# A streamed two-block network on eight cores: another order of late weight buffers, attention's projection moved ahead, and two moves on VectorE

## The chip, the cores and the metric

The kernel runs on one Trainium2 chip as one program on all 8 cores. A core has TensorE (PE in the profile; PEld is its weight load), VectorE (DVE), ScalarE (ACT), GpSimd (POOL) and SyncE (SP), which here issues most of the weight transfers. The metric is the device time of the slowest core, in microseconds (us); lower is better. Each execution is reported with its time and with the span of every core, from its first to its last instruction.

## The reference

One sequence of 512 tokens by 1024 features in float32 goes through two blocks.

The first block has two layers: a convolution mixer (gated input projection, a depthwise convolution of width 31, layer norm, gate, output projection), then a pooling mixer (window means of 2, 4, 8 and 16 tokens, a grouped product, gate, output projection). Each is preceded by an RMS norm with a shift and a scale, and added to the input with a gate; shift, scale and gate come from a small vector `c` times `w_mod`.

The second block, cut to what matters:

```python
hmix = modulate(rmsnorm(x, g_norm1), shift1, scale1)
sb_q, sb_k, sb_v, r_q, r_k, r_v, r_g, br = split(hmix @ w_in)
o_sb  = stick_breaking_attention(sb_q, sb_k, sb_v)        # 16 heads of 64
o_ret = retention(rotary(r_q), rotary(r_k) / 16, r_v)     # 4 heads, 256 by 512
o_ret = silu(r_g) * head_rmsnorm(o_ret)
g_sb, g_ret = split(sigmoid(br + b_branch))
merged = g_sb * (o_sb @ w_proj_sb) + g_ret * (o_ret @ w_proj_ret)
x = x + gate1 * (merged @ w_out)
hffn = modulate(rmsnorm(x, g_norm2), shift2, scale2)
x = x + gate2 * ((silu(a) * u) @ w_ffn_out)               # a, u = hffn @ w_ffn_in
return rmsnorm(x, g_final)
```

## The kernel before

**Stages.** Every core computes the first block for all 512 tokens (features on partitions, `x_sb`, `h_hi`, `h_lo`). In the second block each core keeps 64 tokens of its own; only the attention's keys and values (`sk`, `sv`) and the retention's keys (`rk`) are computed for all tokens.

**Weights.** They are streamed from HBM as 123 tiles, numbered `n` = 0 to 122 in order of use (`w_stream[n]`), 1 MB each (two near the end 0.5 MB). There are two kinds. A wide tile (all of the first block, and `sk`, `sv`, `rk`) is split: ScalarE rounds it to `w_hi`, VectorE subtracts to get `w_lo`, and TensorE does three products a block (`three`, L629 to L631). A part tile is used as it landed, in plain float32: an item such as `rg 2` or `psb 0` is two part tiles of four blocks, with 16 matmuls each (`own_item`, L1000). Behind it ScalarE copies the result (`y_copy`), TensorE turns it (`turn`, L975, issued behind the matmuls of the next item) and VectorE takes it.

**Order.** `plan()` writes the second block's order out by hand; every engine walks through the list and does its part of each entry. The kinds: `sq`, `sk`, `sv` the attention's projections, four groups of `scores`, `after`, `attend`; `br` the gates; `rq`, `rk`, `rv`, `rg` the retention's projections; `ret_scores`, `turn_h`, `mix_h` the retention itself (`mix` = tokens mixed by the decayed scores, then `rv` projects it); `head_squares` and `head_norm` its norm; `psb` the attention's output projection, `pret` the retention's, `out`, `ff` and `ffo` the rest. `("late", n)` has VectorE add n chunks of the modulation's weights into `mod_acc` (L1711), `late_sum` (L781) sums it on TensorE, `split` makes a wide tile's parts (L1477 and L2010). `("drain",)` turns and takes what is pending.

**Buffers.** A landed tile lies in one of 17 slots (`raw_at`). Slots 0 and 1 exist from the start, 2 to 6 from the start of the second block. Slots 7 to 10 lie over the buffers of the split weights: 7 and 9 over `w_hi` and `w_lo` of the first buffer, 8 and 10 over those of the second. Slots 11 to 14 lie over `h_hi` and `h_lo`, 15 and 16 over tables and sums. A late slot joins the round at the tile that `SLOT_OPENS` names, and its first load waits for what `slot_opens` names: all of `rk 3` done for 7 to 10, all of `turn_h` for 11 to 14, the decayed scores for 15, the last `mix_h` for 16. Every other load waits until the tile last in its slot is used up: a part tile when its matmuls are done, a wide tile when its `w_lo` is. SP issues the loads strictly in order (`load`, L582), so one that waits holds all behind it.

In the order of before, `rk 2` is tile 59, `rg 2` 60 and 61, `rk 3` 62, `rg 3` 63 and 64, `rv 0` to `rv 3` 65 to 72, `psb 0` 73 and 74, `psb 1` 75 and 76, `pret` 77 to 84, `out` 85 to 88, `ff` 89 to 110, `ffo` 111 to 122.

**Start.** The first norm's gain comes in four quarters: TensorE sums four chunks (L758), VectorE copies the sum (`mod_copy`, L1807), TensorE spreads it (`mod_turn`, L792 and L795), VectorE makes the norm's input. Between them VectorE subtracts the low parts of the first two tiles by halves (`first_lo`, `second_lo`, L1802).

Of the kernel before, what the change touches and what calls it, by code (L numbers as in the profile page):

```python
# [72 lines left out]

def plan():

    items = [("sk", 0), ("pick_h",), ("split", 2), ("late", 2), ("sv", 0), ("late_sum", 3), ("sq", 0), ("late_turn", 9), ("sq", 1), ("scores", 0), ("late", 3)]
    fill = [("br", 0), ("br", 1), ("br", 2), ("br", 3), ("rg", 0), ("rg", 1)]
    for g in range(GROUPS - 1):
        items += [("split", 2 * g + 3), ("late", (3, 3, 2)[g]), ("sk", g + 1)]
        items += [("late_sum", 5), ("after", g), ("late_turn", 11)] if g == 2 else [("after", g)]  # L80
        items += [fill[2 * g], ("attend", g), ("split", 2 * g + 4), ("late", (2, 3, 0)[g]), ("sv", g + 1), fill[2 * g + 1]]
        items += [("late_sum", 4), ("scores", g + 1), ("late_turn", 10)] if g == 0 else [("scores", g + 1)]
    items += [("rope",), ("gain2",), ("split", 9), ("rk", 0), ("after", 3), ("rq", 0), ("attend", 3), ("gates", "br")]
    items += [("split", 10), ("rk", 1), ("rq", 1), ("ret_scores", 0), ("split", 11), ("rk", 2), ("rg", 2), ("ret_scores", 1)]
    items += [("rk", 3), ("rg", 3), ("ret_scores", 2), ("turn_h", 0), ("ret_scores", 3), ("turn_h", 1), ("mix_h", 0), ("turn_h", 2),
              ("mix_h", 1), ("turn_h", 3), ("mix_h", 2), ("mix_h", 3)]
    items += [("rv", 0), ("gates", "rg"), ("rv", 1), ("head_squares", 0), ("rv", 2), ("head_squares", 1), ("head_norm", 0),
              ("rv", 3), ("head_squares", 2), ("head_norm", 1), ("psb", 0), ("head_squares", 3), ("head_norm", 2),
              ("psb", 1), ("head_norm", 3)]
    items += [("pret", u, i) for i in range(2) for u in range(2)] + [("drain",)]  # L90
    items += [("out", 0), ("out", 1), ("drain",), ("norm2",)]
    items += [("ff", j) for j in range(FFB // 2)]
    items += [("ffo", u, i) for i in range(3) for u in range(2)] + [("drain",), ("final",)]
    return items


PLAN = plan()
TILES = [(item, part) for item in PLAN if item[0] not in STEPS for part in range(1 if item[0] in WIDE else 2)]
N_TILES = N_SB + len(TILES)
TILE_NO = {item: N_SB + i for i, (item, part) in enumerate(TILES) if part == 0}  # L100
# [58 lines left out]
def after_tile(item):  # L159

    return TILE_NO[item] + (0 if item[0] in WIDE else 1)


SLOT_OPENS = {after_tile(("rk", 3)) + 8: (7, 8, 9, 10), after_tile(("rg", 3)) + 13: (15, 11, 12, 13, 14),
              after_tile(("rg", 3)) + 18: (16,)}
RAW_SLOT = [n % 2 for n in range(N_SB + 2)]
_order = list(FIRST_SLOTS)
for _n in range(N_SB + 2, N_TILES):
    _order = list(SLOT_OPENS.get(_n, ())) + _order
    RAW_SLOT.append(_order[0])  # L170
# [93 lines left out]
def build_program(nc, w_stream, mod_stream, x_in, cols_in, const_in, rope_in, own_in, decay_in, out):  # L264
    with ExitStack() as ctx:
        base = 16512

        def place(name, at, n, dt):

            assert at + 4 * n <= 229344 - base, (name, at + 4 * n)  # L270
            return nc.alloc_sbuf_tensor_at(name, [P, n], dt, offset=base + at)

        def blocks(t, w):
            return t[:, :].rearrange("p (b w) -> p b w", w=w)

        def sem(name):
            return ctx.enter_context(nc.semaphore(name))
# [46 lines left out]
        sq = blocks(place("sq", v1 + 40 * K, 2048, F32), T)  # L324
# [30 lines left out]
        rg = blocks(place("rg", var + 20 * K, 2 * KB * OWN, F32), OWN)  # L355
        osb = blocks(place("osb", var + 24 * K, KB * OWN, F32), OWN)
        rq = place("rq", var + 26 * K, 2 * RET_HEADS * OWN, F32)[:, :].rearrange("p (h c t) -> p h c t", h=RET_HEADS, c=2)
# [18 lines left out]
        rk = [blocks(place(f"rk_{i}", v1 + 4 * K * i, 2 * T, F32), T) for i in range(2)]  # L376
# [39 lines left out]
        tile_done = sem("tile_done")  # L416
# [49 lines left out]
        def mod_col(r, part, k):  # L466

            return 24 * r + 8 * part + k
# [35 lines left out]
        def set_ps(n):  # L504

            return at_ps[:, 3, TILE_W:TILE_W + 4 * n].rearrange("p (s h i) -> p s h i", s=2, h=2)

        def set_cols(t, first, n):

            if first < FIRST_GROUPS:  # L510
                return t[:, 0:16].rearrange("p (h k) -> p k h", h=2)[:, 2 * first:2 * first + 2, :].unsqueeze(3)
            return t[:, 4 * first:4 * (first + n)].rearrange("p (i h s) -> p s h i", h=2, s=2)
# [24 lines left out]
                engine.wait_ge(tile_done, n + 1)  # L537

        slot_opens = {2: (h_lo_ready, 8 * 4), 3: (h_lo_ready, 8 * 5), 4: (h_lo_ready, 8 * 5), 5: (x_picked, N_CORES), 6: (x_picked, N_CORES)}
        slot_opens |= {i: (tile_done, TILE_NO[("rk", 3)] + 1) for i in range(7, 11)}  # L540
        slot_opens |= {i: (hk_turned, KB) for i in range(11, 15)}
        slot_opens |= {15: (s_decayed, RET_HEADS), 16: (mix_done, KB // 2)}

# [1087 lines left out]
        def _(dve):  # L1631
# [26 lines left out]
            def root_there(u):  # L1658
                dve.wait_ge(rs_ready, u + 1)

            def norm(u, ks=range(KB)):

                idx = NORM_NO[u]
                r, part = SHIFT[u]

                def lows(k):
                    dve.wait_ge(h_hi_ready, 8 * FILL[u] + k + 1)
                    c = mod_col(r, part, k)
                    nc.vector.scalar_tensor_tensor(h_lo[:, k, :], sa[:, k % 4, :], mods[:, c:c + 1],
                                                   h_hi[:, k, :].bitcast(F32), ALU.add, ALU.subtract).then_inc(h_lo_ready, 1)  # L1670

                for k in ks:
                    if k >= 4:
                        dve.wait_ge(h_lo_ready, 8 * FILL[u] + k - 3)
                    nc.vector.scalar_tensor_tensor(sa[:, k % 4, :], x_sb[:, k, :], gp[:, k:k + 1], rs[:, :], ALU.mult,
                                                   ALU.mult).then_inc(t_ready, 1)
                    if k > ks[0]:
                        lows(k - 1)
                lows(ks[-1])
# [115 lines left out]
            def first_lo(n):  # L1795

                dve.wait_ge(first_w_hi, n + 1)
                nc.vector.tensor_tensor(w_lo[:, n, 0:4], w_raw[:, n, 0:4], w_hi[:, n, 0:4].bitcast(F32), ALU.subtract).then_inc(first_w_lo, 1)

            def second_lo(n, tile):  # L1800
                dve.wait_ge(w_hi_done, tile + 1)
                nc.vector.tensor_tensor(w_lo[:, n, 4:8], w_raw[:, n, 4:8], w_hi[:, n, 4:8].bitcast(F32), ALU.subtract).then_inc(w_lo_done, 1)  # L1802

            first_lo(0)
            for q in range(FIRST_GROUPS):
                dve.wait_ge(mod_read, MOD_CHUNKS * (q + 1))
                nc.vector.tensor_copy(mod_copy[:, :], at_ps[:, 3, 0:TILE_W]).then_inc(mod_copied, 1)  # L1807
                if q == 1:
                    first_lo(1)
                dve.wait_ge(mod_summed, q + 1)  # L1810
                nc.vector.tensor_copy(set_cols(mods, q, 1), set_ps(1)).then_inc(mods_ready, 1)
                dve.wait_ge(mods_ready, q + 1)
                c, gc = mod_col(0, 1, 2 * q), COLS["norm_g"] + 2 * q
                nc.vector.scalar_tensor_tensor(gp[:, 2 * q:2 * q + 2], mods[:, c:c + 2], 1.0, cols[:, gc:gc + 2],
                                               ALU.add, ALU.mult).then_inc(gp_ready, 1)
                dve.wait_ge(gp_ready, q + 1)
                if q == 0:
                    root_there(0)
                norm(0, range(2 * q, 2 * q + 2))
                if q in (1, 2):  # L1820
                    second_lo(q - 1, q - 1)

            def convolve(j, t0, t1):

# [298 lines left out]
            for item in PLAN:  # L2123
# [10 lines left out]
                else:  # L2134
# [23 lines left out]
                    elif kind == "turn_h":  # L2158
                        q = item[1]
# [4 lines left out]
                    elif kind in ("norm2", "final"):  # L2164
                        i = ("norm2", "final").index(kind)
# [122 lines left out]
```

## Time and profile before

| | us |
|---|---|
| median of 3 runs | 863.83 (863.02 to 877.45) |
| the profiled execution | 861.06 |
| its span, core 4, the slowest | 859.3 |
| spans of the 8 cores | 849.9 to 859.3 |

| engine, core 4 | busy us | share |
|---|---|---|
| TensorE, matmuls | 797.2 | 93% |
| TensorE, weight loads | 597.0 | 69% |
| VectorE | 466.6 | 54% |
| ScalarE | 264.4 | 31% |

The core moves 192.57 MB at a mean of 224 GB/s. The page cuts the span into 40 slices of 21.5 us; busy shares are digits in tenths. The chain that ended last is followed from the last instruction back to what released each step. "Idle before" is the time an engine stood still ahead of an instruction, with what ended it in brackets.

### The profile page before, as it was taken

Reading aid. Unit: us, or ns where it says so; the run is one execution under the profiler, and the core shown is the slowest. Engines: PE = TensorE matmul, PEld = TensorE weight load, DVE = VectorE, ACT = ScalarE, POOL = GpSimd, SP = SyncE. Lnnn points to the kernel's source line nnn. Section 1 sums busy time; section 2 is a strip of 40 time slices with the busy share of each in tenths; the row PEclk is TensorE's granted clock in tenths of the full one; section 3 lists DMA queues with packets and bytes.
Section 4 is the critical chain, followed back from the end, with each engine's and each line's share of the span. In section 5 each row is a group of like instructions: output and inputs, shape, how many; then the busy total and the mean of one; then the engine's idle time right before and its main releaser. Section 6 shows DMA issues by size and latency. Waiting matters only on the chain.

```text
span 859.3 us, 11506 instructions; the slowest of 8 cores (849.9 to 859.3 us)
## 1 busy us (share of the span) xinstructions
PE 797.2 (93%) x4854; PEld 597.0 (69%) x4854; DVE 466.6 (54%) x680; ACT 264.4 (31%) x374; POOL 34.2 (4%) x64
## 2 busy tenths in 40 slices
PE   4899999999999999999999799999999999987666
PEld 1476666566678888787898588888877876654433
DVE  1449999999687789857767272632433202110001
ACT  4226323422562643225253143222230033021101
POOL 0000000001001000110100010100000000000000
PEclk9989999999999999999999999999999999989999
DMA  9979877964416334662554779654556629999994
GB/s 242 304 277 273 236 225 240 293 185 111 172 49 228 115 148 151 203 244 88 194 199 177 263 242 346 220 199 148 197 193 240 234 108 319 346 341 344 329 346 200
DMA packets 34610, 192.57 MB, mean 224 GB/s; under 512 B 3840, under 2 KB 4096, under 8 KB 18176
## 3 DMA queue, kind: packets, MB, share of 16 engines
q1 hardware_dynamic: 25920, 155.93, 52.1%
q0 software_dynamic: 8208, 34.61, 13.7%
q10 hardware_dynamic: 432, 1.31, 0.4%
q8 instruction: 38, 0.62, 0.3%
q14 instruction: 12, 0.10, 0.1%
HBM read 182.13 MB, written 0.26 MB: 212 GB/s over the span
## 4 chain that ended last, share of the span: by engine, by line
PE 69%; DMA 16%; DVE 7%; ACT 4%; issue 2%; SPq 1%; DVEq 0%; ACTq 0%
DMA w_raw<-w_stream 14%; PE ps L1000 11%; PE ps L629 10%; PE ps L631 10%; PE ps L630 10%; PE ps L672 7%; PE ps L679 4%; PE at_ps L889 3%; PE at_ps L758 2%; DMA y_sb<-mod_stream 2%; PE at_ps L1134 2%; DVE mod_acc L1711 1%; PE at_ps L1069 1%; ACT w_hi L1232 1%; DVE h_lo L1763 1%
## 5 line engine op out<-in xcount | busy, mean ns | idle before, releaser
L629 PE MATMUL ps<-h_hi,w_hi 128*128 128x512 f32 (+1 forms) x416 | 160.4, 386 | 4.4 <-DVE h_lo L1763 2.9
L630 PE MATMUL ps<-h_lo,w_hi 128*128 128x512 f32 (+1 forms) x416 | 154.8, 372 | 0.0
L631 PE MATMUL ps<-h_hi,w_lo 128*128 128x512 f32 (+1 forms) x416 | 154.8, 372 | 0.0
L1836 DVE SCALAR_TENSOR_TENSOR y_sb<-ypad,cols,y_sb 128x512 f32<-128x512 f32 x208 | 138.2, 745 | 0.0
L1000 PE MATMUL ps<-w_raw,h_own 128*64 128x256 f32 x736 | 90.3, 397 | 15.3 <-DMA w_raw<-w_stream 13.3
L629 PEld LDWEIGHTS ps<-h_hi,w_hi 128*128 128x128 f32 x416 | 79.1, 190 | 24.4 <-issue 7.7
L631 PEld LDWEIGHTS ps<-h_hi,w_lo 128*128 128x128 f32 x416 | 79.1, 190 | 13.9
L630 PEld LDWEIGHTS ps<-h_lo,w_hi 128*128 128x128 f32 x416 | 79.2, 190 | 12.9 <-issue 0.5
L1000 PEld LDWEIGHTS ps<-w_raw,h_own 128*64 128x64 f32 x736 | 54.4, 142 | 45.6 <-DMA w_raw<-w_stream 10.4
L1498 ACT ACTIVATE y_copy<-ps 128x256 f32<-128x256 f32 x35 | 13.4, 383 | 201.4 <-PE ps L1000 201.4
L1232 ACT ACTIVATE w_hi<-w_raw 128x2048 fp32r<-128x2048 f32 x28 | 53.5, 1910 | 39.4 <-PE ps L631 39.4
L1711 DVE SCALAR_TENSOR_TENSOR mod_acc<-mod_chunk,c_silu,mod_acc 128x1024 f32<-128x1024 f32 x42 | 53.9, 1283 | 9.5 <-DMA mod_chunk<-mod_stream 7.0
L1636 DVE TENSOR_TENSOR w_lo<-w_raw,w_hi 128x2048 fp32r<-128x2048 f32 x19 | 43.5, 2289 | 21.3 <-ACT w_hi L1232 21.3
L672 PE MATMUL ps<-h_hi,w_hi 128*128 128x512 f32 x128 | 53.9, 421 | 0.0
L672 PE MATMUL ps<-h_lo,w_hi 128*128 128x512 f32 x128 | 50.2, 392 | 0.0
L2010 DVE TENSOR_TENSOR w_lo<-w_raw,w_hi 128x2048 fp32r<-128x2048 f32 x10 | 22.9, 2288 | 29.7 <-ACT w_hi L1477 29.5
L623 POOL DMA_DIRECT2D mod_chunk<-mod_stream x48 | 25.7, 550 | 323.2 <-DVE mod_acc L1711 168.5
L2100 DVE TENSOR_TENSOR f_own<-at_ps,f_silu 128x128 f32<-128x128 f32 x11 | 3.2, 291 | 64.9 <-ACT f_silu L1508 64.9
L629 PE MATMUL ps<-w_hi,h_hi 128*128 128x256 f32 x128 | 36.7, 286 | 0.3 <-ACT w_hi L1477 0.3
L630 PE MATMUL ps<-w_lo,h_hi 128*128 128x256 f32 x128 | 36.2, 283 | 0.0
L631 PE MATMUL ps<-w_hi,h_lo 128*128 128x256 f32 x128 | 36.2, 283 | 0.0
L679 PE MATMUL ps<-h_hi,w_lo 128*128 128x512 f32 x128 | 32.4, 396 | 0.0
(249 smaller groups left out, 1202.1 us busy)
## 6 DMA issues: line engine op xcount, KB each, us to landing
w_raw<-w_stream SPq DMA_DIRECT2D x119, 1024.0 KB, 9.1
mod_chunk<-mod_stream POOLq DMA_DIRECT2D x48, 512.0 KB, 5.9
mod_chunk<-mod_stream SPq DMA_DIRECT2D x20, 512.0 KB, 5.6
w_lo<-w_raw POOLq DMA_DIRECT2D x9, 1024.0 KB, 10.7
early_chunk<-mod_stream SPq DMA_DIRECT2D x12, 512.0 KB, 5.5
y_sb<-mod_stream SPq DMA_DIRECT2D x8, 512.0 KB, 14.1
gs_sb<-mod_stream SPq DMA_DIRECT2D x8, 512.0 KB, 18.3
w_raw<-w_stream SPq DMA_DIRECT2D x6, 512.0 KB, 19.7
```

What stands on the lines that cost most here:

```text
L623: pool.dma_start(mod_chunk[:, slot], mod_stream[c // MOD_CHUNKS, c % MOD_CHUNKS]).then_inc(late_in[slot], 16)
L629: nc.tensor.matmul(out_ap, a_hi, b_hi, start=start, stop=False, skip_group_check=True)
L630: nc.tensor.matmul(out_ap, a_hi, b_lo, start=False, stop=False, skip_group_check=True)
L631: last = nc.tensor.matmul(out_ap, a_lo, b_hi, start=False, stop=stop, skip_group_check=True)
L672: nc.tensor.matmul(ps[:, bank, m, :], w_hi[:, slot, k, c], part[:, k, :], start=k == 0 and part is h_hi, stop=False, skip_group_check=True)
L679: last = nc.tensor.matmul(ps[:, bank, m, :], w_lo[:, slot, k, c], h_hi[:, k, :], start=False, stop=k == KB - 1, skip_group_check=True)
L889: last = nc.tensor.matmul(at_ps[:, 1 + m, :], diag[:, diag_at[j % 2] + PE_TAPS[j] * m + i, :], ypad[:, m, t:t + T], start=(i == 0), stop=( ...
L1000: last = nc.tensor.matmul(own_ps[bank][r, :], src[:, src0 + k, :], raw_own[raw_slot(n)][:, kk, TILE_W * ab:TILE_W * ab + TILE_W], start=fi ...
L1232: nc.scalar.activation(w_hi[:, slot], w_raw[:, slot], ACT.Copy).then_inc(w_hi_done, 1)
L1636: nc.vector.tensor_tensor(w_lo[:, slot], w_raw[:, slot], w_hi[:, slot].bitcast(F32), ALU.subtract).then_inc(w_lo_done, 1)
L1711: nc.vector.scalar_tensor_tensor(mod_acc[:, :], chunk, c2_silu[:, kb:kb + 1], mod_acc[:, :], ALU.mult, ALU.add).then_inc(late_step, 1)
L1836: nc.vector.scalar_tensor_tensor(y_sb[:, k, :], src[:, t:t + T], cols[:, w + t:w + t + 1], y_sb[:, k, :], ALU.mult, ALU.add).then_inc(conv ...
```

## The change

Four places of the plan and of the buffer table, and one on VectorE:

- `late 2` stands ahead of `split 2` at the start of the second block.
- `psb 0` moves from behind the head norms to behind `rk 2`, `psb 1` to behind `rk 3`; between the last head norms stand now a `drain` and the first `pret` item.
- Slots 8 and 10 open once `rk 2` is done, 7 and 9 once `rk 3` is done; slots 8 and 10 join the round at tile 67, 7 and 9 at 74, 15 and 11 to 14 at 80, 16 at 85.
- At the start, `second_lo` of the first tile moves from behind the second quarter's norm to behind the third quarter's `mod_copy`.

With this `psb 0` is tiles 60 and 61, `rg 2` 62 and 63, `rk 3` 64, `psb 1` 65 and 66, `rg 3` 67 and 68, `rv` 69 to 76; `pret` and all behind it keep their numbers.

```diff
-    items = [("sk", 0), ("pick_h",), ("split", 2), ("late", 2), ("sv", 0), ("late_sum", 3), ...
+    items = [("sk", 0), ("pick_h",), ("late", 2), ("split", 2), ("sv", 0), ("late_sum", 3), ...
-    items += [("split", 10), ("rk", 1), ("rq", 1), ("ret_scores", 0), ("split", 11), ("rk", 2), ("rg", 2), ("ret_scores", 1)]
-    items += [("rk", 3), ("rg", 3), ("ret_scores", 2), ("turn_h", 0), ...
+    items += [("split", 10), ("rk", 1), ("rq", 1), ("ret_scores", 0), ("split", 11), ("rk", 2), ("psb", 0), ("rg", 2), ("ret_scores", 1)]
+    items += [("rk", 3), ("psb", 1), ("rg", 3), ("ret_scores", 2), ("turn_h", 0), ...
-              ("rv", 3), ("head_squares", 2), ("head_norm", 1), ("psb", 0), ("head_squares", 3), ("head_norm", 2),
-              ("psb", 1), ("head_norm", 3)]
-    items += [("pret", u, i) for i in range(2) for u in range(2)] + [("drain",)]
+              ("rv", 3), ("head_squares", 2), ("head_norm", 1), ("drain",), ("head_squares", 3), ("head_norm", 2),
+              ("pret", 0, 0), ("head_norm", 3), ("pret", 1, 0), ("pret", 0, 1), ("pret", 1, 1), ("drain",)]
...
-SLOT_OPENS = {after_tile(("rk", 3)) + 8: (7, 8, 9, 10), after_tile(("rg", 3)) + 13: (15, 11, 12, 13, 14),
-              after_tile(("rg", 3)) + 18: (16,)}
+SLOT_OPENS = {after_tile(("rk", 2)) + 8: (8, 10), after_tile(("rk", 3)) + 10: (7, 9), after_tile(("rg", 3)) + 12: (15, 11, 12, 13, 14),
+              after_tile(("rg", 3)) + 17: (16,)}
...
-        slot_opens |= {i: (tile_done, TILE_NO[("rk", 3)] + 1) for i in range(7, 11)}
+        slot_opens |= {i: (tile_done, TILE_NO[("rk", 2 + i % 2)] + 1) for i in range(7, 11)}
...
                 nc.vector.tensor_copy(mod_copy[:, :], at_ps[:, 3, 0:TILE_W]).then_inc(mod_copied, 1)
                 if q == 1:
                     first_lo(1)
+                elif q == 2:
+                    second_lo(0, 0)
                 dve.wait_ge(mod_summed, q + 1)
...
                 norm(0, range(2 * q, 2 * q + 2))
-                if q in (1, 2):
-                    second_lo(q - 1, q - 1)
+                if q == 2:
+                    second_lo(1, 1)
```

## Rows read from the trace of the kernel before

**Rows 1.** The cores: span and mean granted clock.
```profile
core 4: 859.3 us, clock 0.986
...
core 6: 857.1 us, clock 0.984
```

**Rows 2.** Chain that ended last (start, us, what); then TensorE's waits, 780 to 852 us.
```profile
819.37 28.58 DMA w_raw<-w_stream
...
850.80 0.38 PE at_ps L975 x2
...
PE ps L1000 <- DMA w_raw<-w_stream: 20.8, 22, 1.3
```

**Rows 3.** Stretches, core 4: length, busy by engine, granted clock, DMA share, GB/s.
```profile
655.50:711.00 55.50, 54.20 (x367) 43.36 (x365) 12.58 (x22) 10.29 (x16) 0.00 (x0) 1.00 0.54 198
...
657.00:668.00 11.00, 11.00 (x69) 8.83 (x66) 2.94 (x6) 0.38 (x1) 0.00 (x0) 1.00 0.76 287
...
693.00:704.00 11.00, 10.22 (x62) 8.22 (x62) 0.69 (x1) 1.92 (x4) 0.00 (x0) 1.00 0.00 0
...
711.00:738.00 27.00, 27.00 (x240) 18.36 (x238) 5.52 (x13) 4.79 (x16) 0.00 (x0) 1.00 0.99 328
738.00:845.00 107.00, 81.58 (x654) 50.51 (x652) 8.88 (x25) 11.24 (x31) 0.00 (x0) 0.97 1.00 346
```

**Rows 4.** SP's waits, 640 to 760 us; loads issued at 657.3 and 672 to 676.
```profile
SPq L582 <- PE ps L1000: 91.5, 20, 28.0
...
DMA to landing us min/median/max: 4.7/4.7/4.7
...
DMA to landing us min/median/max: 5.9/12.9/17.3
```

**Rows 5.** The chain from 692 to 715 us.
```profile
692.50 1.73 PE at_ps L1117 x16
...
702.21 3.60 PE ps L1000 x32
705.81 0.37 PE at_ps L975 x2
...
714.12 0.84 PE at_ps L1146 x8
```

**Rows 6.** TensorE in order of time, with the idle time ahead.
```profile
655.30 3.67 PE L1000 MATMUL ps<-w_raw,h_own 128*64 128x256 f32 x32
...
672.05 3.67 PE L1000 MATMUL ps<-w_raw,h_own 128*64 128x256 f32 x32
...
758.64 3.68 PE L1000 MATMUL ps<-w_raw,h_own 128*64 128x256 f32 x16 [2.04 <-DVE h_own L2020]
```

**Rows 7.** Loads issued from 710.5 to 711 us.
```profile
DMA to landing us min/median/max: 27.8/28.6/29.4
```

**Rows 8.** The start: VectorE, TensorE, one stretch of core 4, one of core 6.
```profile
42.23 1.23 DVE L1802 TENSOR_TENSOR w_lo<-w_raw,w_hi 128x1024 fp32r<-128x1024 f32 x1 [5.12 <-ACT w_hi L1358]
...
43.84 0.39 PE L792 MATMUL at_ps<-cols,eye_r 128*128 128x4 f32 x2 [1.96 <-DVE mod_copy L1807]
...
44.00:50.00 6.00, 6.00 (x18) 4.69 (x18) 4.29 (x7) 1.38 (x2) 0.00 (x0) 0.51 0.98 350
...
42.00:44.00 2.00, 2.00 (x13) 1.68 (x13) 1.06 (x3) 1.06 (x1) 0.00 (x0) 1.00 1.02 392
```

**Rows 9.** TensorE's waits from 60 to 460 us, the longest of six.
```profile
PE ps L629 <- DVE h_lo L1763: 2.9, 4, 1.2
```

**Rows 10.** Around `mod_acc`: VectorE, the chain, core 6's wait.
```profile
474.89 2.29 DVE L2010 TENSOR_TENSOR w_lo<-w_raw,w_hi 128x2048 fp32r<-128x2048 f32 x1 [6.59 <-ACT w_hi L1477]
477.10 2.67 DVE L1711 SCALAR_TENSOR_TENSOR mod_acc<-mod_chunk,c_silu,mod_acc 128x1024 f32<-128x1024 f32 x2
...
480.46 5.29 PE ps L1000 x32
...
PE at_ps L781 <- DVE mod_acc L1711: 4.0, 1, 4.0
```

More of the change, by code:

```diff
@@ L74, in plan @@
 def plan():
-    items = [("sk", 0), ("pick_h",), ("split", 2), ("late", 2), ("sv", 0), ("late_sum", 3), ("sq", 0), ("late_turn", 9), ("sq", 1), ("scores", 0), ("late", 3)]
+    items = [("sk", 0), ("pick_h",), ("late", 2), ("split", 2), ("sv", 0), ("late_sum", 3), ("sq", 0), ("late_turn", 9), ("sq", 1), ("scores", 0), ("late", 3)]
     fill = [("br", 0), ("br", 1), ("br", 2), ("br", 3), ("rg", 0), ("rg", 1)]
@@ L83, in plan @@
     items += [("rope",), ("gain2",), ("split", 9), ("rk", 0), ("after", 3), ("rq", 0), ("attend", 3), ("gates", "br")]
-    items += [("split", 10), ("rk", 1), ("rq", 1), ("ret_scores", 0), ("split", 11), ("rk", 2), ("rg", 2), ("ret_scores", 1)]
-    items += [("rk", 3), ("rg", 3), ("ret_scores", 2), ("turn_h", 0), ("ret_scores", 3), ("turn_h", 1), ("mix_h", 0), ("turn_h", 2),
+    items += [("split", 10), ("rk", 1), ("rq", 1), ("ret_scores", 0), ("split", 11), ("rk", 2), ("psb", 0), ("rg", 2), ("ret_scores", 1)]
+    items += [("rk", 3), ("psb", 1), ("rg", 3), ("ret_scores", 2), ("turn_h", 0), ("ret_scores", 3), ("turn_h", 1), ("mix_h", 0), ("turn_h", 2),
               ("mix_h", 1), ("turn_h", 3), ("mix_h", 2), ("mix_h", 3)]
     items += [("rv", 0), ("gates", "rg"), ("rv", 1), ("head_squares", 0), ("rv", 2), ("head_squares", 1), ("head_norm", 0),
-              ("rv", 3), ("head_squares", 2), ("head_norm", 1), ("psb", 0), ("head_squares", 3), ("head_norm", 2),
-              ("psb", 1), ("head_norm", 3)]
-    items += [("pret", u, i) for i in range(2) for u in range(2)] + [("drain",)]
+              ("rv", 3), ("head_squares", 2), ("head_norm", 1), ("drain",), ("head_squares", 3), ("head_norm", 2),
+              ("pret", 0, 0), ("head_norm", 3), ("pret", 1, 0), ("pret", 0, 1), ("pret", 1, 1), ("drain",)]
     items += [("out", 0), ("out", 1), ("drain",), ("norm2",)]
```

## The prediction

> **What bounds the kernel now.** I read the views from the whole to the part. The cores first: the slowest is core 4 with 859.3 us, core 6 has 857.1 us [rows 1]. The program takes 861.06 us in this execution, so 1.8 us lie around the span; the median of the runs, 863.83 us, is 2.8 us above it.
>
> Then the chain that ended last. From 750 us on it runs through transfers of `w_raw`: one piece ends at 847.95 us and releases the last matmuls, which end at 850.80 us, and 8.5 us of final norm and store follow [rows 2]. So the end is the landing of the last weight tile plus about 10 us. TensorE waits for such tiles 22 times from 780 us on, 20.8 us in all [rows 2].
>
> Then the DMA share by stretches [rows 3]. From 738 us to 845 us it is 1.00 at 346 GB/s. Ahead of that the queue is often empty: from 693 to 704 us its share is 0.00, and over the 55.5 us from 655.5 to 711 us it is 0.54, all with TensorE at work. Since every later tile comes at a fixed rate, each us of stream started earlier is a us of the end. SP's waits name the cause: it stands up to 28.0 us behind matmuls of L1000, which must free a buffer [rows 4]. That one is tile 76, `psb 1`'s second half: its slot 6 was last used by tile 65, the first of `rv 0`, which TensorE reaches at 702.21 us [rows 5]. Tiles 70 to 75 have been issued between 672 and 676 us, landed 5.9 to 17.3 us later [rows 4], and then comes nothing till 704.
>
> **What the change does to the loads.** I number tiles as the code does (`n` of `load(n)`), and write the slot table out by its own rule. A part tile takes TensorE 1.8 us, an item of two 3.60 us, the turn behind it 0.37 us [rows 5]. With `psb 0` behind `rk 2` and `psb 1` behind `rk 3`, `rk 3` becomes tile 64 and later items move by two tiles. Tiles 67 and 68 (`rg 3`) go to slots 8 and 10, which open once `rk 2` is done; 74 and 75 to slots 7 and 9, open once `rk 3` is done; 80 waits for the four decayed scores, 81 to 84 for the last `turn_h`, 85 for the last `mix_h`; the rest follow freed tiles.
>
> TensorE's times for the new order, first with nothing gained ahead of it: `rk 2` ends where the item behind it starts now, 655.3 us [rows 6]. `psb 0` to 658.9, `rg 2` to 662.5, turn, `ret_scores 1` and `rk 3` to 676.0 (from 659.0 to 672.05 now [rows 6], 13.1 us, and the turn's 0.4), `psb 1` to 679.6, `rg 3` to 683.2. What follows has its present length: the two items with their turns, 7.9 us, make the last `turn_h` end at 702.2 us instead of 694.23, and `mix_h 3` at 710.1 instead of 702.2 us [rows 5].
>
> Hence the issues: 67 and 68 at 655.5, 69 and 70 at 657 and 659, 71 to 73 by 663, 74 and 75 at 676.0, 76 to 79 by 683.2, 80 at about 690.5, 81 to 84 at 702.2, 85 at 710.2 us. A tile issued to an empty queue lands after 4.7 to 5.9 us [rows 4]; I take 5.3. A tile of 1.049 MB at 342 GB/s, the mean of the two stretches from 711 to 845 us [rows 3], takes 3.06 us. So 67 lands at 660.8, 80 at 700.6; the queue does not run dry at 74, for 73 lands at 679.2 and 74 was asked for 3 us before. It does at 81: asked for at 702.2, landed at 707.5 instead of 703.7, a stall of 3.8 us. Then 85 lands at 719.8 us. Now tile 85 lands at 740.1 us (issued at 710.7, 29.4 us to landing [rows 7]). **The stream is 20 us ahead.** The shares say the same: from 655.5 to 711 us the present queue is empty for 55.5 x (1 - 0.54) = 25.5 us [rows 3]; the new one for 2.2 us at its start and 3.8 us at 81, so 19.5 us less.
>
> Does it stay ahead? From 85 on a tile needs the one 16 or 17 before it used up. Tile 94, due to land at 747.3, needs the first tile of `pret 0`, done at about 732; 102 needs 85, done by 750, and lands at 772. No stop.
>
> What hides is TensorE's own order. The two items moved cost it nothing net: 7.9 us come earlier and go later. Behind `rv 3` the items that covered the head norms are gone; L1146's four groups of 0.84 us [rows 5] stay, but `head_norm 2` now waits for ScalarE's squares and `pret 0` for VectorE's gating. As five or six short steps in a row, each of some 0.4 us like the turn's [rows 5], I put that at 2 us, bounds 0 and 6. It is paid off the path: the landed tiles are ahead of TensorE there. The first feed-forward item starts at 760.6 instead of 758.6 us, its 16 matmuls in 3.68 us at half clock [rows 6]; at 3.97 us an item TensorE would be through at about 828 us. The last tile lands at 849.2 - 20 = 829, TensorE done at 830.8. So the DMA still ends last, but only by about 3 us.
>
> **VectorE's two moves at the start.** TensorE waits 2.0 us for `mod_copy` at 43.84 us, and that copy stands behind `second_lo` (L1802), which waited for a landing at 41.1 us [rows 8]. With the copy ahead of it the mod sum's copy is ready near 40.8 us, so the wait goes, 2.0 us. The granted clock behind that idle stretch is 0.51, 1.2 GHz, for 6 us [rows 8], and twelve matmuls at 0.43 us take 2.4 us more than at the other level. If TensorE is not idle, this may go too. What is late next are the chunks that land at 46 and 49 us. I take 3.5 us of the 4.4; bounds 0 (on core 6 TensorE is busy all through 42 to 44 us at clock 1.00 [rows 8]) and 4.6. `second_lo 1` keeps its place. From 60 to 460 us TensorE waits 7.4 us for other engines and never for a DMA [rows 9], so the shift carries through.
>
> **`late` ahead of `split 2`.** At 479.82 us TensorE has waited 3.3 us for `mod_acc`; VectorE had sat 6.6 us for the `w_hi` of `split 2`, then took 2.3 us for it and 2.7 us for the two late steps [rows 10]. The order swapped, the late steps run from 468.3 us and the sum can start at 476.5. What is behind the wait now, `w_lo` of `sk 1`, is wanted at 488 us only. The item behind the idle stretch takes 5.29 us where others take 3.60 [rows 5, 10]. 3.3 + 1.7 = 5.0 us; I take 4.5, bounds 1 and 5.5 (the two chunks that GpSimd may now fetch among tiles 35 to 37 delay these by up to 3 us, with 8 us of room).
>
> TensorE's 8.0 us shift every free buffer, and so the stream, once more. **Sum**: 859.3 - 20 - 8.0 = 831.3 us. Core 6 has no start gain but the same 4.0 us wait for `mod_acc` [rows 10]: 857.1 - 20 - 5 = 832. With 1.8 us around the span 833.5, in the terms of the median up to 836; I say **834.5 us**.
>
> One rule speaks to the rate. In the short bursts of 657 to 668 us a share of 0.76 moved 287 GB/s, 378 GB/s at full share; in the long stream it is 346 [rows 3]. The Trainium skill, HBM Reference, Specifications (TRN2), says that two cores of a pair share a domain, about 358 GB/s each, and that one alone measures about 425. By the burst's rate 80 lands 4 us earlier and the stall at 81 eats it; by the shared rate the sum stands as it is.
>
> **The rivals.**
> 1. The start's gain is lost: the clock stays at 1.2 GHz there, or the chunks take the wait's place. The core that ends last then shifts by 3 to 4 us: 839 us. For it: core 6 shows no such wait. Against it: two levels seen right behind the idle stretch.
> 2. The stream is thinner: tiles at 3.20 us (the 328 GB/s of 711 to 738 us [rows 3]) instead of 3.06, 54 x 0.14 = 7.6 us, or one more gap: 842 us.
> 3. TensorE becomes the bound: the head norms cost 6 us and more, the clock falls after them. Only 3 us of cover are there, so another 10 us late ends at 847 to 850 us. Against it: the feed-forward's items wait for nothing else now.
> 4. Other side: all cores now stream from 650 us and the rate itself falls. From 3.57 us a tile, 294 GB/s, the lead of 28 us over 54 tiles is gone. At the 287 GB/s of the early bursts, gaps included [rows 3], it is 3.65 us and the time 868 us, slower. Against it: the tail already holds 346 GB/s with all cores streaming.
> That the order does not do what it says (slots reopened late) would be 2 with more gaps.
>
> **How the numbers follow.** A measurement here tells about 2% from no change, 17.3 us: below 846.6 us is faster. Forecast 0.52, rival 1 0.18, rival 2 0.14: together 0.84 faster. Rival 3 0.11 and part of 4, 0.02: same, 0.13. Rival 4 below 274 GB/s: 0.03 slower. The range, 8 in 10: the low end has all gains (20 + 3.8 if the stall at 81 doesn't come, 4.6 and 5.5), 859.3 - 33.9 = 825.4 us and 1.8 around it, rounded down to 825 us. The high end takes in rivals 1 and 2 and the edge of 3: 847 us.
>
> **What would show it.** The DMA share near 1.00 from some 650 us on, with one gap of 2 to 4 us near 695 us; tile 85 landed at about 712 us; SP's longest wait for L1000 under 12 us; TensorE's wait for `mod_copy` and for `mod_acc` gone and its clock 1.00 behind both places; waits for tiles only behind 790 us. Wrong it would be if the share has gaps of over 5 us behind 650 us, if L1000 waits for ScalarE or VectorE behind 750 us, or if rate per tile is above 3.2 us.

## The result, and the profile after

The kernel after took 856.92 us in the median of 6 runs (839.2 to 945.25), the kernel before 863.42 us (861.52 to 881.76, 6 runs). In four of the six runs after and two of the six before one die had a clearly lower granted clock than the other, and the ratio leaves such runs out; it is **0.974, interval 0.9718 to 0.9763**. That is 22.4 us of 863.4, faster; 28.9 us had been forecast. The profiled execution took 839.2 us, its slowest core 837.2 us, 2.0 us lie around it. The prediction's span was 831.3 us.

The cores (span, mean granted clock). The slowest is now core 1, and the spread over all eight is 3.9 us where it was 9.4 us; core 4, slowest before [rows 1], is 25.7 us faster, core 1 (849.9 us before) 12.7 us:

```profile
core 0: 836.9 us, clock 0.982
core 1: 837.2 us, clock 0.990
...
core 4: 833.6 us, clock 0.992
```

The chain that ended last on core 1 (start, us, what):

```profile
760.26 32.61 DMA w_raw<-w_stream
...
794.00 30.93 DMA w_raw<-w_stream
...
824.98 2.81 PE ps L999 x24
827.79 0.38 PE at_ps L974 x2
```

(The change takes one line out ahead of these, so L999 is L1000 of before, L581 is L582.) The last transfer of the chain ends at 824.9 us and releases the last matmuls, as before [rows 2], and the last tile lands at 826.2 us: the stream still sets the end. TensorE's wait for tiles, 700 to 837 us, core 1:

```profile
PE ps L999 <- DMA w_raw<-w_stream: 11.8, 10, 1.7
```

It was 20.8 us [rows 2]; on the other cores after it is 7.7 to 10.8 us. So TensorE has 8 to 12 us of cover under the stream (it would be through that much earlier if every tile were there), where 3 had been forecast.

Stretches of core 1 (length, busy by engine, granted clock, DMA share, GB/s), against [rows 3]:

```profile
646.00:700.00 54.00, 52.71 (x360) 42.93 (x359) 12.60 (x22) 5.72 (x11) 0.00 (x0) 1.00 0.92 304
...
706.00:735.00 29.00, 28.35 (x250) 18.93 (x246) 5.01 (x12) 7.03 (x19) 0.00 (x0) 1.00 1.00 331
...
735.00:820.00 85.00, 71.42 (x590) 44.44 (x588) 8.87 (x25) 10.69 (x30) 0.00 (x0) 0.98 1.00 332
```

The queue that was empty nearly half of the time from 655 to 711 us [rows 3] is now busy 0.92 of the time from 646 us on, and then fully. But the full queue brings 332 GB/s, not 346. What SP waits for, 640 to 760 us:

```profile
SPq L581 <- PE ps L999: 56.1, 32, 6.4
SPq L581 <- PE ps L630: 24.1, 2, 12.4
SPq L581 <- PE at_ps L1116: 12.2, 1, 12.2
```

The 28.0 us behind one part tile's matmul [rows 4] are gone, the longest is 6.4 us. The 24.1 us behind L630 are the waits of tiles 67 and 74 for `rk 2` and `rk 3`; the 12.2 us are the forecast wait of tile 81 for the last `turn_h`. The load of tile 85, issued at 700.0 us, and that of tile 67, issued at 645.9 us:

```profile
DMA to landing us min/median/max: 14.0/14.0/14.0
...
DMA to landing us min/median/max: 6.3/6.3/6.3
```

Tile 85 landed at 714.1 us; it was 740.1 us on core 4 before (29.4 us after its issue [rows 7]) and 728.9 us on core 1. Tile 80 landed at 694.5 and tile 81, issued at 692.0, at 700.0 us, 5.5 us apart where a tile takes 3.2: the forecast stall of 3.8 us measured 2.3.

### The profile page after: what moved, and what is told of

Read it like the earlier page. It is cut to its first block, busy times and chain, and to the rows that moved or that the text cites. A ratio compares the mean times of both kernels' runs of the same rounds, so it can differ in the third digit from the quotient of the medians.

```text
span 837.2 us, 11503 instructions; the slowest of 8 cores (833.3 to 837.2 us)
## 1 busy us (share of the span) xinstructions
PE 791.2 (95%) x4854; PEld 593.9 (71%) x4854; DVE 466.5 (56%) x680; ACT 264.9 (32%) x374; POOL 34.2 (4%) x64
## 4 chain that ended last, share of the span: by engine, by line
PE 76%; DMA 10%; DVE 7%; ACT 3%; issue 2%; SPq 1%; DVEq 0%; ACTq 0%
PE ps L999 12%; PE ps L628 12%; PE ps L629 11%; PE ps L630 11%; DMA w_raw<-w_stream 8%; PE ps L671 7%; PE ps L678 4%; PE at_ps L888 3%; PE at_ps L757 3%; DMA gs_sb<-mod_stream 2%; PE at_ps L1133 2%; PE at_ps L1068 1%; ACT w_hi L1231 1%; PE at_ps L1056 1%; PE at_ps L1082 1%
## 5 line engine op out<-in xcount | busy, mean ns | idle before, releaser
L630 PE MATMUL ps<-h_hi,w_lo 128*128 128x512 f32 (+1 forms) x416 | 153.9, 370 | 0.0
L628 PEld LDWEIGHTS ps<-h_hi,w_hi 128*128 128x128 f32 x416 | 78.5, 189 | 24.2 <-issue 7.6
L999 PE MATMUL ps<-w_raw,h_own 128*64 128x256 f32 x736 | 85.7, 386 | 2.9 <-DVE h_own L2021 2.0
L630 PEld LDWEIGHTS ps<-h_hi,w_lo 128*128 128x128 f32 x416 | 78.6, 189 | 13.8
L629 PEld LDWEIGHTS ps<-h_lo,w_hi 128*128 128x128 f32 x416 | 78.7, 189 | 12.7 <-issue 0.5
L999 PEld LDWEIGHTS ps<-w_raw,h_own 128*64 128x64 f32 x736 | 52.1, 139 | 30.4 <-issue 5.4
L671 PE MATMUL ps<-h_hi,w_hi 128*128 128x512 f32 x128 | 53.9, 421 | 0.0
L671 PE MATMUL ps<-h_lo,w_hi 128*128 128x512 f32 x128 | 50.2, 392 | 0.0
L622 POOL DMA_DIRECT2D mod_chunk<-mod_stream x48 | 25.7, 550 | 317.6 <-DVE mod_acc L1710 160.2
L630 PE MATMUL ps<-w_hi,h_lo 128*128 128x256 f32 x128 | 36.2, 283 | 0.0
L671 PEld LDWEIGHTS ps<-h_hi,w_hi 128*128 128x128 f32 x128 | 24.0, 188 | 11.7 <-issue 7.4
## 6 DMA issues: line engine op xcount, KB each, us to landing
w_raw<-w_stream SPq DMA_DIRECT2D x119, 1024.0 KB, 11.8
gs_sb<-mod_stream SPq DMA_DIRECT2D x8, 512.0 KB, 18.1
```

The costliest lines, as they stand in the source:

```text
L622: pool.dma_start(mod_chunk[:, slot], mod_stream[c // MOD_CHUNKS, c % MOD_CHUNKS]).then_inc(late_in[slot], 16)
L628: nc.tensor.matmul(out_ap, a_hi, b_hi, start=start, stop=False, skip_group_check=True)
L629: nc.tensor.matmul(out_ap, a_hi, b_lo, start=False, stop=False, skip_group_check=True)
L630: last = nc.tensor.matmul(out_ap, a_lo, b_hi, start=False, stop=stop, skip_group_check=True)
L671: nc.tensor.matmul(ps[:, bank, m, :], w_hi[:, slot, k, c], part[:, k, :], start=k == 0 and part is h_hi, stop=False, skip_group_check=True)
L999: last = nc.tensor.matmul(own_ps[bank][r, :], src[:, src0 + k, :], raw_own[raw_slot(n)][:, kk, TILE_W * ab:TILE_W * ab + TILE_W], start=fi ...
```

## The experiments

All are on the full problem with eight cores except where said. A ratio is always against the kernel before in runs on the same chip. That matters: on the chip of the first four, the kernel before took 878.88 us at a mean granted clock of some 0.95, on the other two 861.54 and 860.73 us at some 0.987.

**`order_alone`**: the change without its two moves on VectorE.

```diff
-    items = [("sk", 0), ("pick_h",), ("late", 2), ("split", 2), ...
+    items = [("sk", 0), ("pick_h",), ("split", 2), ("late", 2), ...
...
-                elif q == 2:
-                    second_lo(0, 0)
...
-                if q == 2:
-                    second_lo(1, 1)
+                if q in (1, 2):
+                    second_lo(q - 1, q - 1)
```

> The new order and the new slots, without the two moves on VectorE. Theory (the head start of the weight stream makes the gain): the wait of 3 to 4 us for mod_acc stays, the DMA share is near 1.00 from rk 2's end on, tile 85 lands 15 to 20 us sooner than before, and the time is 845 to 849 us (ratio 0.98). Rival (the moves on VectorE carry the gain, the stream is hidden anyway): 858 us or more.

Measured: 865.83 us, ratio 0.9844 (0.9789 to 0.9899). The order of the items brings a gain of its own, but with this wide interval the run alone can't say how much of the whole.

**`psb_late_slots`**: `order_alone`, and slots 7 to 10 all open behind `rk 3`, so that two no longer open a wide tile ahead.

```diff
-SLOT_OPENS = {after_tile(("rk", 2)) + 8: (8, 10), after_tile(("rk", 3)) + 10: (7, 9), ...
+SLOT_OPENS = {after_tile(("rk", 3)) + 8: (7, 8, 9, 10), ...
...
-        slot_opens |= {i: (tile_done, TILE_NO[("rk", 2 + i % 2)] + 1) for i in range(7, 11)}
+        slot_opens |= {i: (tile_done, TILE_NO[("rk", 3)] + 1) for i in range(7, 11)}
```

> As order_alone, but slots 7 to 10 all open only once rk 3 is done and join at tile 72, as before the change. Theory: tiles 72 to 75 come some 5 us later, but the stream stands at tile 81 anyway, so the end is only 1 to 2 us later than in order_alone: 847 to 850 us. Rival (opening two slots a wide tile ahead is what lengthens the stream): 853 us or more.

Measured: 867.67 us, ratio 0.984 (0.9781 to 0.99), against 0.9844 without the edit. The two intervals alone would leave room for 7 us either way; the loads narrow it down. Counted from the end of `rk 2`, in the median of the eight cores, tile 80 landed after 52.2 us where it took 47.5 in `order_alone`, but tile 85 after 68.7 (69.1) and the last tile after 179.8 (180.7). The tiles come later at first, and the wait at tile 81 levels it, as expected.

**`slots_alone`**: the kernel before with the two slots opened early, its items in the old order.

```diff
-SLOT_OPENS = {after_tile(("rk", 3)) + 8: (7, 8, 9, 10), ...
+SLOT_OPENS = {after_tile(("rk", 2)) + 8: (8, 10), after_tile(("rk", 3)) + 11: (7, 9), ...
...
-        slot_opens |= {i: (tile_done, TILE_NO[("rk", 3)] + 1) for i in range(7, 11)}
+        slot_opens |= {i: (tile_done, TILE_NO[("rk", 2 + i % 2)] + 1) for i in range(7, 11)}
```

> The kernel before with slots 8 and 10 open once rk 2 is done, 7 and 9 once rk 3 is done, nothing else. Theory: tile 76 still waits for the first tile of rv 0, so the empty stretch of 11 us ahead of it gets longer by what is loaded sooner, and the time stays: 861 to 865 us. Rival (two more buffers early are two tiles, 6 us, of head start): 857 us.

Measured: 879.1 us, ratio 0.9994 (0.9972 to 1.0017): nothing. SP's longest wait, 640 to 760 us, core 2:

```profile
SPq L582 <- PE ps L1000: 90.3, 19, 27.4
```

And a stretch of the same core:

```profile
709.00:720.00 11.00, 10.22 (x61) 8.41 (x62) 0.69 (x1) 2.39 (x4) 0.00 (x0) 1.00 0.00 0
```

The wait of some 28 us and the empty queue are as in [rows 4] and [rows 3]. Two tiles fetched early only make SP stand earlier at the tile whose slot `rv 0` must free. What removes the wait is that `psb`'s items, which need those tiles, stand ahead.

**`front_alone`**: the kernel before with the two moves on VectorE (the edit of `order_alone`, the other way round).

> The kernel before with the two moves on VectorE alone (late ahead of split 2, second_lo behind the copy of the third quarter). Theory: TensorE's wait for mod_acc (0.6 to 4 us by core) goes, the cores that were last reach rv 0 5 to 10 us sooner, the others 0 to 3 us, and the slowest core ends 4 to 7 us sooner: 856 to 860 us. Rival (given back later): 863 us.

Measured: 877.65 us, ratio 0.9986 (0.9963 to 1.0009), 1.2 us, and no change can't be excluded; the expected 4 to 7 us are missed. The cores show where at least a part went. Before, core 4 comes late to the stream and its neighbour, core 5, early; core 5 is through when core 4 fetches its last tiles. The same stretch of the first profile of the kernel before, core 4 and then core 5:

```profile
841.00:848.00 7.00, 4.96 (x43) 2.70 (x42) 0.00 (x0) 0.38 (x1) 0.00 (x0) 1.00 0.91 380
...
841.00:848.00 7.00, 4.86 (x28) 3.53 (x24) 2.46 (x6) 2.90 (x6) 0.00 (x0) 0.74 0.00 0
```

Core 4 gets 380 GB/s at a share of 0.91, its last tiles among them, while core 5 fetches nothing; in the full part of that stretch it is 423 GB/s:

```profile
840.00:846.00 6.00, 4.91 (x44) 2.78 (x42) 0.00 (x0) 0.00 (x0) 0.00 (x0) 1.00 1.01 423
```

In `front_alone` the two cores of the slowest pair end nearly together (875.4 and 875.1 us on 0 and 1). There is no trace of the kernel before on this chip, but `slots_alone`, as fast as it, can stand in. Its slowest core ended `rk 2` at 672.0 us, had its last tile at 867.2 and ended at 877.3 us; the slowest core of `front_alone` did so at 667.0, 863.5 and 875.4 us. Of 5.0 us gained, 3.7 are left at the last tile and 1.9 at the end. The five tiles behind 117 took 13.1 us instead of 10.0: the late core's gain was partly taken back, as it no longer has the pair's stream to itself at the end. That a core without a neighbour streams faster is what `single_core` tests.

**`after_again`**, the change once more, beside `order_again`, the kernel of `order_alone`, on a second chip, to size the moves on VectorE.

> The changed kernel once more, beside the next one on one chip. Theory (the moves on VectorE bring the lagging core of a pair level with the other, and then both stream at the pair's shared rate): 1 to 3 us below the order alone. Rival (they are worth what TensorE gains at the sum, 5 us and more): 5 us or more below it.

> The new order and slots without the moves on VectorE, on the chip of after_again. Theory: ratio to before 0.976 to 0.984, 1 to 3 us above after_again. Rival: 5 us or more above it.

Measured: `after_again` 838.92 us, ratio 0.9734 (0.9715 to 0.9753); `order_again` 842.76 us, ratio 0.979 (0.9766 to 0.9815). The difference, 0.0056 of 861.5 us, is 4.8 us, by the two intervals some 2 to 7.5 us: nearer to the rival's 5 us than to the theory's 1 to 3, which it doesn't exclude. The place where it shows is the wait for `mod_acc`. `order_again`, TensorE in order of time, core 2 and then core 1 (idle time ahead in brackets):

```profile
475.98 0.64 PE L780 MATMUL at_ps<-mod_acc,one_col 128*32 128x256 f32 x8 [3.73 <-DVE mod_acc L1710]
...
471.08 0.64 PE L780 MATMUL at_ps<-mod_acc,one_col 128*32 128x256 f32 x8 [0.57 <-DVE mod_acc L1710]
```

Their spans:

```profile
core 1: 831.1 us, clock 0.986
core 2: 839.8 us, clock 0.987
```

The core that waited 3.7 us was 4.9 us behind there and ends 8.7 us behind. With the move, in the kernel after, VectorE takes its `w_lo` step of `split 2` behind the late steps, at 471.35 us:

```profile
471.35 2.29 DVE L2011 TENSOR_TENSOR w_lo<-w_raw,w_hi 128x2048 fp32r<-128x2048 f32 x1 [4.28 <-ACT w_hi L1476]
```

and TensorE goes from the sum into the next item with no idle time:

```profile
477.54 3.67 PE L999 MATMUL ps<-w_raw,h_own 128*64 128x256 f32 x32
```

3.67 us at a granted clock of 1.00, where the item behind the wait took 5.29 us [rows 10].

At the start the gain is less sure. TensorE's wait for `mod_copy` is down to 0.5 us (2.0 us [rows 8]), but the idle time can come at another place. `after_again`, core 2, which has the move, in order of time:

```profile
50.34 0.64 PE L757 MATMUL at_ps<-gs_sb,csil 128*32 128x256 f32 x8 [1.72 <-DMA gs_sb<-mod_stream]
```

and a stretch:

```profile
50.00:58.00 8.00, 7.66 (x28) 6.00 (x29) 3.56 (x7) 1.38 (x2) 0.00 (x0) 0.58 0.56 179
```

Here there is idle time of 1.72 us at a chunk 6 us on, and the clock behind it is 0.58 as it was 0.51 [rows 8].

**`order_late`**: the change with only its move at the start undone (`late` stays ahead of `split 2`). Beside it, on a third chip, **`after_more`**, the change a third time.

```diff
-                elif q == 2:
-                    second_lo(0, 0)
...
-                if q == 2:
-                    second_lo(1, 1)
+                if q in (1, 2):
+                    second_lo(q - 1, q - 1)
```

> The changed kernel with second_lo back behind the norm of the second quarter. Theory (late ahead of split 2 is what brings the lagging cores level; the move at the start does next to nothing, as TensorE's start varies by core and execution from 61 to 67 us with it too): within 1.5 us of after_more. Rival (both moves count alike): 2 us or more above it.

> The changed kernel on the chip of h_slots_again and order_late, for the comparison: ratio 0.972 to 0.976.

Measured: `order_late` 843.82 us, ratio 0.9799 (0.9764 to 0.9834); `after_more` 845.33 us, ratio 0.9807 (0.9774 to 0.984), where 0.972 to 0.976 had been expected. The two times show no difference, but their intervals leave room for some 4 us. The end of `rk 2` tells more. It is where the next item starts, here on core 1 of `order_late`, its latest, and on core 2 of `order_again`, shown above:

```profile
647.91 3.67 PE L999 MATMUL ps<-w_raw,osb 128*64 128x256 f32 x32
...
651.28 3.67 PE L999 MATMUL ps<-w_raw,osb 128*64 128x256 f32 x32
```

Over the eight cores `rk 2` ended at 643.7 to 647.9 us in `order_late`, at 644.3 to 647.1 us in `after_more` and at 643.8 to 646.9 us in the profiled execution after; in `after_again` at 643.4 to 649.3 us, the last of these being core 2 with its idle time at the chunk. Without both moves it was at 644.4 to 652.1 us (`order_again`), and before at 645.4 to 655.3 us. So `late` ahead of `split 2` alone brings the late cores level, and the move at the start adds nothing that is seen there. A core that comes late out of the start is found with and without it: TensorE's first matmul of L671 (L672 before) starts at 78.8 us on core 4 before and at 73.4 to 75.2 on the others, and at 78.4 us on core 2 of `after_again` and at 72.4 to 74.8 on the others. That the change itself came out at 0.9807 has another reason. Stretches of `after_more`, core 1 (span 844.1 us) and core 3 (832.8 us):

```profile
700.00:820.00 120.00, 115.96 (x816) 71.04 (x814) 14.32 (x38) 20.28 (x50) 0.00 (x0) 0.79 0.99 334
...
700.00:820.00 120.00, 115.50 (x900) 72.34 (x898) 14.33 (x38) 20.27 (x50) 0.00 (x0) 0.89 0.99 333
```

The end of core 1's chain:

```profile
806.78 4.36 PE ps L999 x32
811.55 4.36 PE ps L999 x32
816.33 19.07 PE ps L999 x144
```

The streams run alike, at 334 and 333 GB/s. But core 1's granted clock is 0.79, between the two levels of 1.2 and 2.4 GHz, an item takes 4.36 us instead of 3.60 [rows 5], and no transfer stands in the chain: TensorE is the bound there, and the core ends 11.3 us later than core 3. Five of the six executions of `after_more` had such a pair, with a mean clock of 0.96 over the whole span; the sixth took 837.42 us.

**`half_tail`**, to see what TensorE would need if the stream were no limit.

```diff
+                if n > TILE_NO[("out", 1)] + 1:
+                    floats //= 2
```

> The changed kernel loading only the first half of each tile from 89 on; the other half of the buffer keeps old numbers, so 17 MB less are moved and TensorE does the same work. It shows what is left when the stream does not bound the end. Theory from the trace after (TensorE waits 12 us for tiles from 110 on): 10 to 13 us below after_again. The prediction's step (only 3 us of cover): 3 to 4 us below it.

The kernel leaves out half of each of the 34 last tiles, so its output is not the reference's; TensorE does all of its matmuls. Measured: 837.66 us, ratio 0.975 (0.9697 to 0.9803), no faster than the change; the expected 10 to 13 us are missed. The cores of the profiled execution:

```profile
core 0: 840.9 us, clock 0.964
...
core 2: 824.1 us, clock 0.987
core 3: 822.9 us, clock 0.989
core 4: 832.9 us, clock 0.973
```

Stretches, core 0 and core 3:

```profile
700.00:820.00 120.00, 115.97 (x830) 71.56 (x828) 14.32 (x38) 20.25 (x50) 0.00 (x0) 0.80 0.60 190
...
700.00:820.00 120.00, 112.88 (x952) 73.77 (x948) 17.07 (x45) 23.49 (x57) 0.00 (x0) 0.96 0.61 192
```

The share fell to 0.60 on both. At a clock of 0.96 the core then ends at 823 us, 8 to 15 us ahead of the 831.1 to 837.6 us of the cores of `after_again`: that is the stream's price on such a core. At 0.80 it ends at 841 us whatever the stream does. Cores 4 to 7, at 0.87 over the same stretch, end at 832.9 to 835.1 us without waiting for a tile, where the same cores of `after_again`, at 0.87 too and with the whole stream, end at 833.4 to 835.5 us. The time of the program is that of the slowest core, so it hides what core 3 gains.

**`h_slots`** and, on the third chip, **`h_slots_again`**: the change with two of the slots of `hk` opened at half of the turns, to shorten the gap ahead of tile 81.

```diff
-... after_tile(("rg", 3)) + 12: (15, 11, 12, 13, 14),
+... after_tile(("rg", 3)) + 12: (15, 11, 13, 12, 14),
...
-        slot_opens |= {i: (hk_turned, KB) for i in range(11, 15)}
+        slot_opens |= {i: (hk_turned, KB // 2 if i % 2 else KB) for i in range(11, 15)}
```

> The changed kernel with slots 11 and 13 (the first half of h_hi and h_lo) open once two of the four turn_h are done, not all four, and taken in the order 15, 11, 13, 12, 14. Theory (the stream is the bound and stands 2 to 4 us at tile 81): 2 to 3 us below after_again. Rival (TensorE is the bound by then, or the pair's shared rate eats it): within 1 us of after_again.

> h_slots once more beside the changed kernel. Theory: where the granted clock stays at 1.00 the stream ends 2 to 3 us sooner and so does the program, ratio 0.969 to 0.972; where a die is granted 0.81 from 700 us on, TensorE sets the end and the time is that of the changed kernel or above. Rival: no difference in either.

Measured: 840.55 us, ratio 0.9747 (0.9661 to 0.9833), and 837.36 us, ratio 0.9768 (0.9721 to 0.9815). Tile 81 was issued at 679.1 us instead of some 690, and the last tile landed at 817 to 822.6 us on the cores, against 820.7 to 827.2 us in `after_again`: the stream did gain 4 to 5 us. The time did not follow in `h_slots`, where 2 to 3 us had been expected and where cores 0 and 1, at 841.9 and 842.8 us, had a mean clock of 0.962 and 0.960 and TensorE set their end. Both intervals overlap those of the change beside them, and only two of the six executions of `h_slots_again` had such a pair, against five of `after_more`: whether this version beats the change stays open.

**`single_core`**, the change on one core, so that no neighbour shares its stream.

```diff
-    nc = bacc.Bacc("TRN2", target_bir_lowering=False, num_devices=N_CORES)
+    nc = bacc.Bacc("TRN2", target_bir_lowering=False, num_devices=1)
...
-    results = run_bass_kernel_spmd(nc, by_core, core_ids=list(range(N_CORES))).results
-    return np.concatenate([r["out_t"].transpose(1, 0, 2).reshape(D, OWN).T for r in results])[None]
+    results = run_bass_kernel_spmd(nc, by_core[:1], core_ids=[0]).results
+    return np.concatenate([results[0]["out_t"].transpose(1, 0, 2).reshape(D, OWN).T] * N_CORES)[None]
```

> The changed kernel run on one core alone; the other cores' tokens are left out (its own 64 tokens are repeated in the output). Theory (the late stream's rate is what two cores of a pair share): with no neighbour the stretch from 735 us on moves over 380 GB/s, a tile takes 2.4 to 2.7 us, as core 4 of the kernel before took for its last tiles, and TensorE, not the stream, sets the end: a span of 815 to 826 us. Rival (the rate of 333 GB/s is the core's own limit): 3.1 us a tile and a span of 832 us or more.

Measured, in one execution: 819.49 us, span 817.3 us. Stretches:

```profile
706.00:735.00 29.00, 27.70 (x244) 19.32 (x245) 6.10 (x15) 4.73 (x15) 0.00 (x0) 1.00 1.01 422
...
735.00:785.00 50.00, 46.80 (x379) 29.45 (x375) 6.32 (x18) 8.67 (x24) 0.00 (x0) 0.93 1.01 420
```

The end of the chain:

```profile
793.16 15.69 PE ps L999 x144
808.85 0.38 PE at_ps L974 x2
```

Alone the core gets 420 to 422 GB/s at full share, 2.5 us a tile; with its neighbour streaming, core 1 after got 331 to 332. The last tile landed at 791.7 us and TensorE, in the chain to the end, never waited for one. The theory's marks, over 380 GB/s and 815 to 826 us, are met. The Trainium skill, HBM Reference, Specifications (TRN2), has two cores on a shared domain, about 358 GB/s each, and about 425 alone. The second figure agrees with the 422 here; the first is 8% above the 332 that was measured, and the measurement counts.

## Why the prediction was right, and where it missed

The direction and the mechanism held: the stream starts ahead, TensorE is covered, and the stream ends last. The time of 0.974 of the kernel before lies inside the range; 6.5 us of the 28.9 forecast are missing.

In the profiled execution the miss can be placed. The forecast for the slowest core, less its 8 us, against core 1 after:

| part | forecast | measured |
|---|---|---|
| tile 67 landed | 652.8 | 652.2 |
| tile 67 to 85 | 59.0 | 61.9 |
| tile 85 to the last tile | 109.1 | 112.1 |
| last tile to the end | 10.1 | 11.0 |
| span | 831.0 | 837.2 |

(The parts' sum is 0.3 us under the recorded 831.3 by rounding.)

That the first row agrees is luck. The forecast took core 4, which ended `rk 2` at 655.3 us, and gave it 8 us. Core 1 had been 9.4 us ahead of core 4 there already and gained nothing. Core 4 itself gained more than forecast ahead of the stream (`rk 2` ended at 645.0 us, 10.3 us earlier) and less behind it: its span is 833.6 us.

**The term that was mis-sized is the time of a tile**, "a tile of 1.049 MB at 342 GB/s ... takes 3.06 us", and with it that the later tiles keep the pace that core 4 had. With both cores of the pair streaming to the end, core 1 got 332 GB/s, 3.16 us a tile. Two things make the difference to the 346 GB/s of [rows 3]:

- At the end core 4 was alone. Core 5 had its last tile at 838.8 us, and with both streaming core 4 got 341 GB/s, not 346:

```profile
738.00:838.00 100.00, 76.68 (x614) 47.84 (x610) 8.88 (x25) 11.24 (x31) 0.00 (x0) 0.97 0.99 341
```

- The rate with both streaming was itself lower after. Over 735 to 820 us the eight cores had 339 to 341 GB/s before and 332 to 336 after. No run here shows why.

From tile 85 to the last one the step took 3.0 us more than forecast: 1.2 us up to tile 117, where both cores streamed before as well, and 1.8 us behind it, where core 4 had been alone. From 67 to 80 it measured 42.3 us where 39.8 were forecast, 3.25 us a tile, which is over the 3.2 us that the prediction named as a sign of being wrong. Over 652 to 692 us the queue was full (a share of 0.99) at 330 GB/s, which makes 1.5 of these 2.5 us; the last one is not placed. With 0.4 us from tile 80 to 85 that is 2.5 + 0.4 + 3.0 = 5.9 us. Another 0.9 us came behind the last tile, and 0.6 us were won ahead of tile 67. Rival 2, a thinner stream, is thus in the main what happened, at 5.9 of the 7.6 us it was priced at.

- **The order.** `order_again` measures it at 0.021 of 861.5 us, 18.1 us, where 20 were forecast. The tiles' issues came as worked out (67 at 645.9 us and 85 at 700.0 us, where the forecast with its 8 us gives 647.5 and 702.2).
- **The two slots opened a wide tile ahead** were part of that working and are worth nothing measurable, neither in the new order (`psb_late_slots`, where the last tile comes no later) nor in the old (`slots_alone`). The 20 us of the forecast, 18.1 as measured, are the order's.
- **`late` ahead of `split 2`**, 4.5 us. `order_again` gives both moves on VectorE together 4.8 us, and by the ends of `rk 2` in `order_late` they are this move's, so this term holds, for the cores that had the wait. The odd ones had little of it before (0.6 to 1.5 us), and gained little: TensorE's `rk 2` ended at 645.9 us on core 1 before and at 645.8 after.
- **The move at the start**, 3.5 us, is not found: `order_late` ends `rk 2` as early as the change, and in one core that is shown the idle time turns up at a chunk instead. Rival 1 described this. The 3 to 4 us that it priced are not missing at `rk 2`, though: the latest core ended it at 646.9 us, where the forecast gives 647.3, as `late` alone brings the cores level. In the old order even both moves together gave 1.2 us (`front_alone`).
- **The head norms**, 2 us. They measured about 1.1. The chain of core 1 (start, us, what):

```profile
716.73 0.85 PE at_ps L1145 x8
...
717.99 0.31 ACT rs_head L1536
...
718.61 0.44 DVE o_raw L2118
719.07 0.43 DVE ret L2120
719.54 3.67 PE ps L999 x32
723.22 1.03 PE at_ps L1145 x8
724.25 10.54 PE ps L999 x96
```

  From the first item of `rv 0` to `pret 0` it is 19.6 us (19.2 before without the two items that were moved away), from there to `out` 16.7 us (15.9 before).
- **TensorE's cover**, "only by about 3 us". It is 11.8 us on core 1, 7.7 to 10.8 on the others. The first feed-forward item started 3.1 us earlier than the 752.6 us that the forecast gives with its 8 us:

```profile
749.51 3.71 PE L999 MATMUL ps<-w_raw,h_own 128*64 128x256 f32 x20 [2.04 <-DVE h_own L2021]
```

  and the stream came some 5 us late. But this holds at a high granted clock only. On pairs of cores at 0.79 to 0.81 the cover is gone and TensorE ends last, at 841 to 844 us (`after_more`, `half_tail`, `h_slots`). Rival 3 had such an end, by costly head norms and a clock that falls after them; here the clock fell ahead of them (in `after_more`, core 1, it is 0.81 from 704 to 708 us, with TensorE busy all the time). This is part of why the ratio of the change went from 0.9734 to 0.9807 between two chips.
- **Rival 4**, a rate that falls so far with all cores streaming that the lead is lost, is excluded: 332 GB/s against the 294 from which it decides. What the prediction held against it, 346 GB/s "with all cores streaming", was misread: with all streaming it was 341.

What stays open: what makes the clock of a pair stay at 0.8 from some 700 us on in one execution and not in the next, and whether `h_slots` beats the change.

## What to carry to other kernels

Where the end is set by a stream that is full, look for the time in which its queue stands empty earlier on, and move to the front the work whose tiles can be fetched then; opening a buffer sooner brought nothing here while the queue, which keeps its order, stood at another one. Take the rate of such a stream from a stretch in which the neighbouring core streams too: a core that lags has the end of it to itself and shows a rate that is lost as soon as the lag is mended. And count cover under a stream at the lower clock also, before the stream is called the only bound.

## What the runs showed of the hardware

Of the stream: 331 to 341 GB/s per core at full share with both cores of a pair at it (before 339 to 341 over 735 to 820 us, after 332 to 336), 423 at a share of 1.01 on a core of the full program whose neighbour was through (840 to 846 us), 420 to 422 on a core alone.

Of TensorE's clock: in one execution of one program, cores 0 and 1 held 0.80 over 700 to 820 us while core 3 of the same die held 0.96 (`half_tail`), with busy times of 115.97 and 112.88 us. The chips differ too: the same kernel before took 878.88 us on one and 861.54 us on another.
